# One weight group's first parts made earlier in the recurrence, and small vectors made one group later at the start

## What was changed

Three edits. In both lists (ScalarE and VectorE) `derive` now stands in front of the work behind the second group, so it comes after the third group's units; it stood behind the work of the first group, ahead of them. On TensorE `rows_of_inverse` comes after two units of the second group, not after three. In `lru_step(6)`, the last one with three chunks, the first three units of g_r's first group are made: on ScalarE between the gates' tanh and the exponentials, on VectorE ahead of the wait for those exponentials. `ahead[0] = 3` leaves the fourth unit at its old place. `later` gives way to a flag.

```diff
--- before.py
+++ after.py
@@ -729,6 +729,11 @@
                 act.wait_ge(s.act, c.next("act"))
 
 
+            def split_next(name, n):
+
+                split([p for p in phases if p.name == name][0].body[0], slice(0, n))
+                ahead[0] = n
+
             def lru_step(j):
                 chunks = list(range(3 * j, min(3 * j + 3, RC)))
                 if j:
@@ -740,6 +745,8 @@
                     nc.scalar.activation(TX[:, e, :], PX[:, b, T:2 * T], ACT.Tanh, scale=0.5, bias=der(D_HBX + n))\
                         .then_inc(s.bdd, 1)
                     act.wait_ge(s.bdd, c.next("bdd"))
+                if j == 6:
+                    split_next("g_r", 3)
                 for n in chunks:
                     e = n % 3
                     nc.scalar.activation(AA[:, e, :], TA[:, e, :], ACT.Exp, scale=der(D_NSP + n),
@@ -1092,14 +1099,14 @@
                 }.get(name) or post(name[:-1])
 
             between = {"tables": tables}
-            pending, later, ahead = [], [derive], [0]
+            pending, first_group, ahead = [], True, [0]
             for ph in phases:
                 if ph.name in between:
                     pending.append(between[ph.name])
                     continue
                 fn, J = post(ph.name), len(ph.body)
                 for j, grp in enumerate(ph.body):
-                    if later:
+                    if first_group:
                         for h in range(DC // UK):
                             first_high(h)
                             split(grp, slice(h, h + 1))
@@ -1121,8 +1128,8 @@
                         job()
                     if split_late(ph, j) is not None:
                         split(grp, slice(split_late(ph, j), None))
-                    pending = [lambda fn=fn, j=j: fn(0, j)] + later
-                    later = []
+                    pending = ([derive] if first_turn(ph, j) else []) + [lambda fn=fn, j=j: fn(0, j)]
+                    first_group = False
 
                 def turn(i):
                     for j, grp in enumerate(ph.body):
@@ -1861,8 +1874,12 @@
                         job()
                     if split_late(ph, j) is not None:
                         split(grp, slice(split_late(ph, j), None))
-                    pending = ([first_diagonal, first_rows] if later else []) + [lambda fn=fn, grp=grp, j=j: fn(grp, 0, j)] + later
-                    later = []
+                    pending = [lambda fn=fn, grp=grp, j=j: fn(grp, 0, j)]
+                    if first_group:
+                        pending = [first_diagonal, first_rows] + pending
+                    elif first_turn(ph, j):
+                        pending = [derive] + pending
+                    first_group = False
 
                 def turn(i):
                     for j, grp in enumerate(B):
@@ -2242,7 +2259,7 @@
                         if first and j == 0 and ph.name == "attn":
                             mid = {0: last_transposes}
                         elif first and first_turn(ph, j):
-                            mid = {2: rows_of_inverse}
+                            mid = {1: rows_of_inverse}
                         elif first and j == 2 and ph.name == "attn":
                             mid = {0: lambda: sum_squares(1)}
                         elif j == 0 and ph.name == "conf1":
```

## The program it belongs to

```python
h = rmsnorm(x, g_mix[i])
proj = h @ w_in[i]
x_r, g_r, q, k, v, gate_r, gate_a = jnp.split(proj, IN_SPLIT_POINTS, axis=-1)
xc = causal_depthwise_conv(x_r, conv_w[i], conv_b[i])
y_r = jax.nn.gelu(g_r) * rg_lru(xc, w_rg_a[i], b_rg_a[i], w_rg_x[i], b_rg_x[i], lru_lambda[i])
y_r = y_r @ w_rnn_out[i]
q = head_rmsnorm(q..., q_gain[i]); k = head_rmsnorm(k..., k_gain[i])
...
def rg_lru(x, w_a, b_a, w_x, b_x, lam):
    r = sigmoid(blockwise(x, w_a) + b_a); i = sigmoid(blockwise(x, w_x) + b_x)
    log_a = -LRU_C * r * softplus(-lam)
    u = sqrt(-expm1(2.0 * log_a)) * (i * x)
    h_t = exp(log_a)_t * h_(t-1) + u_t
```

## The kernel as it stood

| what | value |
|---|---|
| profiled execution | 2965.72 us, span 2963.8 us |
| TensorE (PE) busy | 2901.2 us, 98% |
| VectorE (DVE) busy | 2106.0 us, 71% |
| ScalarE (ACT) busy | 1365.7 us, 46% |
| weight DMA queue | 509.68 MB, 54.7% of 16 engines' span |
| PE waiting for DVE's WL | 19.1 us in 12 waits, longest 6.8 |
| one L1161 on DVE, mean | 1232 ns |
| one L630 on ACT, mean | 1049 ns |
| mean granted clock of TensorE | 0.994 |
| PE idle before a g_r group, at 827.59, 851.13, 874.47, 897.82 us | 0.49, 0.60, 0.41, 0.43 us |
| last units of gate_r's last group end on PE; gate matmuls after them (L2054) | 794.51 us; 1.89 us |

### One profiled run, no edit

How to read it: one execution, slowest core, us unless ns; L and a number is a source line. 1 busy time by engine, 2 the same in 40 slices (tenths; PEclk the granted TensorE clock), 3 DMA queues, 4 the chain that set the end, 5 groups by cost and what they waited for, 6 DMA issues and landing times.

```text
span 2963.8 us, 44808 instructions
## 1 busy us (share of the span) xinstructions
PE 2901.2 (98%) x16476; PEld 2520.7 (85%) x16476; DVE 2106.0 (71%) x2367; ACT 1365.7 (46%) x1645; POOL 427.6 (14%) x400
## 2 busy tenths in 40 slices
PE   7999999999999999999999999999999998999998
PEld 6888888888888888888888888888888787888887
DVE  5766757875677677676666667876887756788766
ACT  5545444436654444443344344544344545434453
POOL 1000000203010000000000000014951100890110
PEclk9999999999999999999999999999999999999999
DMA  6454556663355666656565566566555454555455
GB/s 200 155 159 153 169 175 194 198 193 111 120 178 190 190 191 188 210 185 195 174 189 176 187 196 189 175 194 194 171 177 163 137 195 145 176 167 186 138 171 171
DMA packets 504145, 520.52 MB, mean 176 GB/s; under 512 B 17720, under 2 KB 487851, under 8 KB 503752
## 3 DMA queue, kind: packets, MB, share of 16 engines
q1 hardware_dynamic: 499104, 509.68, 54.7%
q0 software_dynamic: 4080, 6.30, 0.8%
q10 hardware_dynamic: 824, 2.69, 0.3%
HBM read 516.49 MB, written 2.12 MB: 175 GB/s over the span
## 4 chain that ended last, share of the span: by engine, by line
PE 59%; DVE 9%; ACT 3%; issue 2%; POOL 0%; DVEq 0%; ACTq 0%; POOLq 0%
PE PG L1900 34%; PE PG L1903 17%; DVE WL L1161 3%; PE PG L1934 2%; PE PG L1932 2%; PE PG L1933 2%; ACT WH L630 1%; DVE G L1174 1%; DVE MIX L1631 1%; DVE G L1401 0%; DVE TT L1343 0%; DVE F L1174 0%; PE PX L1994 0%; ACT YH L727 0%; PE PX L1953 0%
## 5 line engine op out<-in xcount | busy, mean ns | idle before, releaser
L1900 PE MATMUL PG<-XH,WH 128*128 128x512 f32 x4864 | 1550.2, 400 | 23.1 <-DVE WL L1161 15.3
L1161 DVE TENSOR_TENSOR WL<-RAW,WH 128x1024 fp32r<-128x1024 f32 (+1 forms) x948 | 1136.9, 1232 | 464.9 <-ACT WH L630 454.2
L630 ACT ACTIVATE WH<-RAW 128x1024 fp32r<-128x1024 f32 (+1 forms) x972 | 993.2, 1049 | 770.9 <-PE PG L1903 511.1
L1903 PEld LDWEIGHTS PG<-XH,WL 128*128 128x128 f32 x4864 | 917.3, 189 | 217.1
L1903 PE MATMUL PG<-XH,WL 128*128 128x256 f32 x4864 | 958.8, 279 | 0.0
L1900 PEld LDWEIGHTS PG<-XH,WH 128*128 128x128 f32 x4864 | 747.1, 190 | 38.9 <-issue 30.0
L1900 PE MATMUL PG<-YH,WH 128*128 128x512 f32 x2336 | 736.3, 396 | 3.8 <-DVE WL L1161 3.8
L1903 PEld LDWEIGHTS PG<-YH,WL 128*128 128x128 f32 x2336 | 438.9, 188 | 103.7
L1903 PE MATMUL PG<-YH,WL 128*128 128x256 f32 x2336 | 459.1, 278 | 0.0
L1900 PEld LDWEIGHTS PG<-YH,WH 128*128 128x128 f32 x2336 | 356.0, 189 | 6.9 <-issue 5.5
L1174 DVE TENSOR_REDUCE G<-PG 128x512 f32<-128x1024 f32 x182 | 221.8, 1219 | 26.7 <-PE PG L1903 26.6
(11 more groups left out here) (270 smaller groups left out, 1723.8 us busy)
## 6 DMA issues: line engine op xcount, KB each, us to landing
RAW<-in_w_in_dram SPq DMA_DIRECT2D x488, 512.0 KB, 4.7
RAW<-in_w_ffn_gu_dram SPq DMA_DIRECT2D x176, 512.0 KB, 4.6
RAW<-in_w_ffn_down_dram SPq DMA_DIRECT2D x88, 512.0 KB, 4.6
RAW<-in_w_out_dram SPq DMA_DIRECT2D x64, 512.0 KB, 4.7
RAW<-in_w_rnn_out_dram SPq DMA_DIRECT2D x40, 512.0 KB, 4.5
RAW<-in_w_attn_out_dram SPq DMA_DIRECT2D x32, 512.0 KB, 4.6
RAW<-in_w_o_dram SPq DMA_DIRECT2D x32, 512.0 KB, 4.7
RAW<-in_w_ple_gate_dram SPq DMA_DIRECT2D x32, 512.0 KB, 5.0
```

Of the source, the lines that this page charges most:

```text
L630: nc.scalar.activation(WH[:, u % SLOTS, 0:nk, :], RAW[:, u % SLOTS, 0:nk, :], ACT.Copy)\
L1161: V_.tensor_tensor(WL[:, u % SLOTS, 0:nk, :], RAW[:, u % SLOTS, 0:nk, :], WH[:, u % SLOTS, 0:nk, :].bitcast(fp), ALU.subtract).then_inc(s. ...
L1900: mm(PG[:, 2 * par + j, :], WH[:, slot, kk, P * j:P * j + P], x, start=grp.opens and n == 0 and kk == 0, stop=False)
L1903: last = mm(PG[:, 2 * par + j, T:2 * T], WL[:, slot, kk, P * j:P * j + P], x[:, 0:T], start=False, stop=grp.closes and n == len(units) - 1 ...
```

## A guess before measuring

TensorE was taken as 98% busy, so the change counts through its idle time and what follows: 2966.6 - 6.3 (start) - 0.6 (recurrence) = 2959.7 us, range 2957.2 to 2963.2.

## On the chip

Run time stayed within half a per cent, down by 0.25%.

The changed kernel takes 2959.43 us (median of 11 runs, 2957.74 to 2960.94) beside 2966.73 us for the kernel before on the same chips: 7.3 us less, ratio 0.9975, 95% interval 0.9966 to 0.9983. The interval excludes no change; it allows any gain from about 5 to 10 us. The profiled execution took 2957.74 us, the quickest of the eleven, with a span of 2955.8 us, so the traces differ by 8.0 us where the medians differ by 7.3.

What follows compares the result with a forecast made beforehand.

Steps and rivals of the forecast that it cites:

- The third group's wait of 6.8 us disappears, and its half clock with it: At the start: TensorE's 6.8 us idle ahead of the third group and its half-clock first unit (4.5 us for about 2.8) go.
- The small vectors now delay the fourth group by 2.0 us, too short for the clock: Start: fourth group's first WL comes at about 55.0 us, wanted at 53.0; clock loss would cost 1.7 us more.
- Net 6.3 us at the start: Start of the kernel: net saving after the removed third-group loss and the new wait ahead of the fourth, 6.3 us.
- 8.5 us lost: Start, kernel before: 6.8 us idle ahead of the third group plus its first unit taking 4.5 us for about 2.8.
- VectorE reached the second group's evacuation: Start, on VectorE: the second group's evacuation would be reached only 1.0 us earlier than before.
- The small vectors held it: Start, on VectorE: derive and its round trips, now behind the third group's units, would take 5.4 us.
- In the recurrence the wait is moved to the next group and grows to 6.6 us: End of recurrence: the 5.4 us wait goes; g_r's second group gets weights at 814.3, TensorE free at 807.7.
- Half clock again behind the moved wait: Second g_r group: TensorE runs at half clock again after the 6.6 us wait; no separate size given.
- 0.6 us won there, since the chain of splits and gelu paces g_r: Later g_r groups: bound by splits and gelu (idle 0.4 to 0.6 us), a chain starting 0.6 us earlier; net 0.6 saved.
- The early units held ScalarE's exponentials back: Recurrence: three early units delay ScalarE's exponentials, and VectorE's step behind them, by 3.0 us.
- the last step begins: Recurrence: one unit left afterwards (1.2 us instead of 4.6) pays back the delay; last step starts only 0.3 us earlier.
- The way to slower: Recurrence's 3.0 us delay not paid back, fourth group waiting as long as the third did, half clock included: 2969.6 us; slower 0.04.

## Afterwards

### Why the prediction was right

The forecast was 2959.7 us from 6.3 us won at the start and 0.6 us in the recurrence; the measured time is 2959.43 us, 7.3 us under the kernel before, and the traces give 6.4 us at the start and 1.0 in the recurrence. **The main cause is the start, where VectorE reaches the third group's weights in time because the inverse roots are spread one unit earlier and the small vectors are made behind those weights: with the early units in the recurrence taken out and the rest kept, the kernel took 2959.94 us, 6.9 of the 7.3 us.** The step-by-step reading:

- *The third group's wait of 6.8 us disappears, and its half clock with it.* Right. The trace of before shows the third group's first matmuls after 6.80 us of idle, at granted clock 0.60 over 4.5 us; the changed kernel waits 0.23 us and keeps 1.00. Ahead of these weights, VectorE's list held the wait for the root spread, then the first group's evacuation and the small vectors, so each of them counted: the root spread alone one unit earlier gave 2963.61 us, the small vectors alone behind the weights 2962.22 us, and in the traces the third group's wait fell from 6.80 to 4.01 and 3.01 us. Each alone still left a stretch at half clock. The Trainium skill, in "DVE: scalar operands, raw-bit mode, write accounting and state across instructions", section 5 (Flops that outlive an instruction), calls the engine's queue one in-order queue; the trace agrees: TensorE was through with the second group at 39.0 us, and VectorE, with the small vectors in front, began that group's evacuation only at 47.35 us.
- *The small vectors now delay the fourth group by 2.0 us, too short for the clock.* Right in kind: the profile shows 1.55 us of idle, with the granted clock at 1.00 before and behind it; against the same place without a wait the fourth group is 1.8 us late.
- *Net 6.3 us at the start.* 6.4 us measured: 6.57 less of the wait, 1.64 less at half clock (13.72 to 12.08 us from the third group's start to the wide sums behind it), and 1.80 more ahead of the fourth group. The forecast's own terms, 8.5 us lost less a new wait of 2.0, make 6.5; it gave no term for the 0.2, and the 0.23 us that the third group still waits is of that size. One step was off and cost little: VectorE reached the second group's evacuation 1.6 us earlier (21.83 us behind TensorE's start of that group before, 20.21 now), not 1.0. The small vectors held it for 4.9 us (42.41 to 47.35), not 5.4, mostly because ScalarE's part of them began 0.23 us behind the start of VectorE's second copy and not 0.63; why it did so wasn't tested.
- *In the recurrence the wait is moved to the next group and grows to 6.6 us.* Right. It went from 5.41 us ahead of g_r's first group to 6.55 us ahead of its second. It is the last recurrence step that this group waits for: with that step left out the wait was 1.29 us and the kernel took 2951.97 us.
- *Half clock again behind the moved wait.* Right; it lasted about 3.2 us of work in the profiled run, against about 6 us before the change. The forecast gave its length no price, and it needed none: the later g_r groups wait for VectorE's weights, not for TensorE.
- *0.6 us won there, since the chain of splits and gelu paces g_r.* The mechanism held and the term was too small: with the recurrence edit alone the fifth g_r group came 1.0 us sooner in the trace, as with the whole change (the time, 2966.33 us against 2966.86, can't resolve it). The early units held ScalarE's exponentials back by 2.9 us, not 3.0; VectorE makes one unit instead of four afterwards, so the last step begins 0.6 us earlier, not 0.3 (19.21 us behind the step before it, 19.84 before the change). Another 0.4 us comes from the fourth unit of g_r's second group: before the change VectorE had waited for ScalarE's part of it, which stood behind a slot that TensorE still held, and now it doesn't wait.
- *The way to slower* (the delay in the recurrence not paid back, and as long a wait ahead of the fourth group as there was ahead of the third) did not happen: the fourth group's weights had 13.1 us of TensorE's work in front of them (39.23 to 52.33 us) and were ready 1.55 us late, and in the recurrence the one unit left made up for the delay.

### What to carry to other kernels

When a small job is moved out from in front of one group, work out at once when the same engine reaches the group after it: the wait lands there when all that this engine does from one group's first weights to the next group's, the moved job included, takes longer than the matmuls between them. Here VectorE took 14.65 us (37.86 to 52.51), 4.9 of them for the small vectors, and TensorE 12.5; so 6.8 us of waiting became 1.6 us. And try such edits together as well as one by one: either of the two alone kept the half clock, and only both got rid of it. Work made earlier inside a chain that already paces the next phase only moves the wait: removing 5.4 us ahead of one group gave 1.0 us in the trace, because the unchanged last step still stood ahead of the next group's weights. Price a wait by what ends the chain behind it, not by its length.

### What the runs showed of the hardware

- In the two stages of the change, where TensorE was busy without a break up to each gap, its granted clock stayed at full (2.4 GHz) through gaps of 0.2 to 1.6 us. With gaps of 3.0, 4.0, 5.4, 6.6 and 6.8 us it fell to half (1.2 GHz). After the 4.0 us gap the first matmul pair still ran at full clock (0.72 us) and the half came while the engine was busy (0.63, then 0.50).
- How long the half clock lasts isn't set by the length of the gap: about 3.5 us of work after 6.80 us idle in the kernel before, and about 4.6 after the same 6.80 with only the recurrence edit; about 6.0 us after 5.41; about 3.2 after 6.55 with the whole change, and about 4.5 after 6.56 with only the recurrence edit. So two traces of the same code can differ by half a microsecond or more at each such gap.
- A switch of ScalarE's table took 1.28 us in each of the eight square roots of the recurrence (ScalarE had sat idle for VectorE before each, and VectorE then waited for the result). The Trainium skill, in "ScalarE: Activation LUTs", under What ACT_TABLE_LOAD costs, gives 1283 ns for the load itself, and the trace agrees. The same section of the Trainium skill adds a drain of about 1380 ns, 2.66 us in all for a switch; the traces here don't show that part. In the changed kernel the load at 813.41 us is followed by its tanh at 814.70, and without the last step VectorE's wait for that tanh was 1.27 us shorter (0.82, not 2.09).
